# Low parts of split weights written by GpSimd instead of VectorE beside four attention stages

### What is the reference?

```python
# first block
x = x + hybrid_mixer(rms_norm(x))     # differential attention + forgetting attention, gates, w_o
x = x + hier_moe(rms_norm(x))         # 32 experts
x = rms_norm(x)
# second block
x = x + rms_norm(hybrid_mixer_2(rms_norm(x)))   # native sparse attention + mLSTM, w_out
x = x + rms_norm(memory_cross_attention(rms_norm(x), rms_norm(mem)))
x = x + rms_norm(swiglu_ffn(rms_norm(x)))
```

### Which lines change?

GpSimd gets a copy of the function that writes low parts, and VectorE's list of steps no longer calls its own in the four attention stages. In the differential stage GpSimd writes 8 low parts, in the forgetting stage 6 (between the masked rows), in the sparse stage 3, in the mLSTM stage 2 (after the masked rows of heads 1 and 2): 19 of 128 x 2048. The other low parts stay with VectorE.

```diff
+            def ge_lead_to(p):
+                for n in range(ge_led[0], p + 1):
+                    e, ks, cs, last, _ = pieces[n]
+                    hi, lo = piece(n)
+                    for w in ge_at(("high", n)):
+                        ge.wait_ge(*w)
+                    ge.tensor_tensor(lo, loaded(e)[:, ks, cs], hi.bitcast(F32), ALU.subtract).then_inc(
+                        *ge_done("weights low by pool", ("low", n), *([("entry used", e)] if last else [])))
+                ge_led[0] = p + 1
+
+            def ve_left(p):
+                pass
+
+            def ve_leads_from(p):
+                led[0] = p
...
             def ve_diff():
-                beats = beside_diff(ve_lead, ve_keep)
+                beats = beside_diff(ve_left, ve_keep)
...
                 go_on(beats)
+                ve_leads_from(jobs["gb0"][1])
                 S.close("ve", "diff")
...
             def ve_fox():
-                beats, tick = beside_fox(ve_lead, no_gate), ticker(HEADS, ve_diff_head)
+                beats, tick = beside_fox(ve_left, no_gate), ticker(HEADS, ve_diff_head)
...
+            def ge_diff():
+                ge_led[0] = jobs["dv"][1]
+                ge_lead_to(jobs["ga0"][0])
+                S.close("ge", "diff")
+
             def ge_fox():
                 for w in ge_at(*S.ends("diff")):
                     ge.wait_ge(*w)
+                lows = (jobs["ga0"][1], jobs["ga1"][0], jobs["gb1"][0], jobs["gb0"][0])
                 for p in range(4):
                     for m in range(2):
                         if p > 1:
                             for w in ge_at(("max", "fs", 4 * (p - 2) + 3, m)):
                                 ge.wait_ge(*w)
                         ge_row("f", 2 * p + m, NB1[p % 2][m])
+                    ge_lead_to(lows[p])
                 S.close("ge", "fox")
...
             def ve_nsa():
-                beats = beside(ve_lead, ("mqk", ve_conv, 4, 2), ("mv", ve_keep("mv", by_columns(mv)), 8, 1), at=2)
+                beats = beside(ve_left, ("mqk", ve_conv, 4, 2), ("mv", ve_keep("mv", by_columns(mv)), 8, 1), at=2)
...
+            def ge_nsa():
+                ge_led[0] = jobs["mv"][0]
+                ge_lead_to(jobs["og"][0])
+                S.close("ge", "nsa")
+
             def ge_ml():
...
                     ge_row("m", h, NB3[h % 2])
+                    if h in (1, 2):
+                        ge_lead_to(jobs["og"][1] if h == 1 else jobs["wout0"][0])
...
             def ve_ml():
-                beats = beside(ve_lead, ("og", lambda c: None, 4, 2))
+                beats = beside(ve_left, ("og", lambda c: None, 4, 2))
```

More of the change, by code:

```diff
@@ L629, in sp_used_jobs @@
                     sp_used(*sorted({pieces[p][0] for p in jobs[job]}))
-            led = [0, 0]
+            led, ge_led = [0, 0], [0]
             def ve_lead_to(p):
@@ L3235, in ve_nsa @@
                 go_on(beats)
+                ve_leads_from(jobs["wout0"][1])
                 S.close("ve", "nsa")
@@ L4150, in gpsimd @@
                 ge_start()
+                ge_diff()
                 ge_fox()
@@ L4156, in gpsimd @@
                 ge_combine()
+                ge_nsa()
                 ge_ml()
```

### Where does the old version spend its time?

How to read it: one execution, slowest core, us unless ns; L and a number is a source line. 1 busy time by engine, 2 the same in 40 slices (tenths; PEclk the granted TensorE clock), 3 DMA queues, 4 the chain that set the end, 5 groups by cost and what they waited for, 6 DMA issues and landing times.

```text
span 1783.4 us, 24947 instructions
## 1 busy us (share of the span) xinstructions
PE 1735.3 (97%) x10361; PEld 1304.4 (73%) x10361; DVE 889.9 (50%) x1845; ACT 619.7 (35%) x1095; POOL 126.0 (7%) x82
## 2 busy tenths in 40 slices
PE   8999999999999999999999999999999999999998
PEld 6878777887655555555578867667888888888786
DVE  4455455454366555655553676664734622222323
ACT  4434365424111111111153457554624522222222
POOL 1000110221000000000000000001101100000121
PEclk9999999999999999999999999999999999999999
DMA  8412100468999999999945402014421142213201
GB/s 298 160 48 76 67 24 24 158 251 322 407 414 424 424 424 424 424 424 424 418 175 210 144 22 69 2 47 168 148 74 60 49 153 94 95 48 141 95 24 48
DMA packets 81805, 334.55 MB, mean 188 GB/s; under 512 B 6263, under 2 KB 16119, under 8 KB 64792
## 3 DMA queue, kind: packets, MB, share of 16 engines
q1 hardware_dynamic: 78056, 326.09, 46.8%
q0 software_dynamic: 2336, 4.20, 0.7%
q10 hardware_dynamic: 1296, 2.62, 0.4%
HBM read 326.60 MB, written 10.49 MB: 189 GB/s over the span
## 4 chain that ended last, share of the span: by engine, by line
PE 86%; DVE 6%; DMA 3%; ACT 3%; issue 2%; POOL 0%; DVEq 0%; POOLq 0%; ACTq 0%
PE ps L566 81%; DMA otf<-in_w 2%; PE ps L1013 1%; PE ps L3127 1%; DVE splitr L641 1%; PE ps L848 1%; PE ps L2257 1%; PE ps L2302 1%; DVE xf L3518 1%; DVE arenaf L3209 1%; ACT splitr L652 1%; DMA arenaf<-in_w_out 0%; ACT arenaf L1002 0%; DVE arenaf L3227 0%; DMA xf<-in_x 0%
## 5 line engine op out<-in xcount | busy, mean ns | idle before, releaser
L566 PE MATMUL ps<-hr,splitr 128*128 128x512 f32 (+1 forms) x2784 | 572.1, 364 | 2.5 <-DVE hr L902 1.3
L566 PEld LDWEIGHTS ps<-hr,splitr 128*128 128x128 f32 x2784 | 470.0, 190 | 84.1 <-issue 5.2
L566 PE MATMUL ps<-splitr,hr 128*128 128x512 f32 (+1 forms) x1488 | 274.5, 343 | 1.6 <-DVE splitr L641 0.8
L566 PEld LDWEIGHTS ps<-splitr,hr 128*128 128x128 f32 x1488 | 234.1, 190 | 35.1 <-DVE splitr L641 1.2
L641 DVE TENSOR_TENSOR splitr<-ring,splitr 128x2048 fp32r<-128x2048 f32 x60 | 140.5, 2343 | 204.6 <-ACT splitr L652 204.6
L2374 DVE TENSOR_TENSOR xf<-xf,ps 128x512 f32<-128x512 f32 x248 | 153.5, 681 | 54.4 <-PE ps L566 54.2
L566 PE MATMUL ps<-arenaf 128*64 128x256 f32 (+7 forms) x1376 | 173.2, 363 | 4.0 <-ACT arenaf L823 1.7
L652 ACT CAST splitr<-ring 128x2048 fp32r<-128x2048 f32 x60 | 114.2, 1905 | 135.5 <-PE ps L566 135.5
L2328 ACT ACTIVATE junkr<-ps,arenaf 64x512 fp32r<-64x512 f32 x62 | 42.3, 682 | 292.7 <-PE ps L566 291.9
L566 PEld LDWEIGHTS ps<-arenaf 128*64 128x64 f32 (+2 forms) x1376 | 106.0, 151 | 44.8 <-issue 13.7
L641 DVE TENSOR_TENSOR splitr<-arenaf,splitr 128x2048 fp32r<-128x2048 f32 x27 | 62.4, 2310 | 102.4 <-ACT splitr L652 102.4
(11 more groups left out here) (429 smaller groups left out, 1954.2 us busy)
## 6 DMA issues: line engine op xcount, KB each, us to landing
ring<-in_w SPq DMA_DIRECT2D x22, 2048.0 KB, 22.9
arenaf<-in_w SPq DMA_DIRECT2D x22, 2048.0 KB, 21.8
splitf<-in_w SPq DMA_DIRECT2D x20, 2048.0 KB, 22.7
hf<-in_w SPq DMA_DIRECT2D x20, 2048.0 KB, 22.7
otf<-in_w SPq DMA_DIRECT2D x11, 2048.0 KB, 22.8
ring<-in_w_in SPq DMA_DIRECT2D x10, 2048.0 KB, 10.5
ring<-in_w_gate_up SPq DMA_DIRECT2D x7, 2048.0 KB, 7.8
arenaf<-in_w_in SPq DMA_DIRECT2D x4, 2048.0 KB, 8.6
```

What stands on the lines that cost most here:

```text
L566: return te.matmul(out, lhsT, rhs, start=start, stop=stop)
```

### What were the times without the change?

| what | before |
|---|---|
| median of 3 runs | 1785.67 us (1782.95 to 1788.99) |
| span of the profiled execution | 1783.4 us |
| TensorE busy | 1735.3 us (97%) |
| VectorE busy | 889.9 us (50%) |
| ScalarE busy | 619.7 us (35%) |
| GpSimd busy | 126.0 us (7%) |
| differential stage and forgetting stage | about 95 to 190 us and 190 to 308 us of the span |
| sparse stage and mLSTM stage | about 1020 to 1143 us and 1143 to 1215 us |

### What did the forecast say?

TensorE, close to full, bounds any gain by its 13.6 us idle. Shorter queues give 5 to 6 us, VectorE hold-ups take back 2 to 3: some 2.5 us gained, 1785.7 to 1783.2; predicted 1783 us, range 1777 to 1789.

### What happened to the run time?

Slower: a run takes 0.63% more time than it did.

The changed kernel is slower: 1797.18 us (median of 5 runs, 1794.05 to 1801.30) against 1786.59 us (5 runs, 1782.95 to 1789.03); the ratio is 1.0063, with a 95% interval of 1.0047 to 1.0078. The span of the profiled execution went from 1783.4 to 1795.4 us, by 12.0 us, so the two traces show a loss of this size.

The account below looks back on a forecast made before the run.

Parts of the forecast that it names:

- The step that failed: VectorE's two-input operations in the attention stop up to 4.6 us behind some GpSimd low parts, giving back 2 to 3 us.
- the bound of a gain: TensorE's idle time beside the attention stages, 2.7 and 10.9 us, 13.6 in all, most of it softmax waits.
- The gain that was expected: Attention units no longer queue behind VectorE's low parts: three sparse places at about 1.5 us, two forgetting under 1; 5 to 6 us.
- GpSimd's later low parts: Each low part ready about 2.3 us later after its high part; nearly all slack with two buffers of some 14 us.
- the masked rows of the last forgetting heads: Made at 262.94, they now queue behind a low part until about 272 us, about when needed.
- Its strongest way to the other side: 19 passes each stop a softmax unit 2.7 us, a fifth reaches TensorE: loses 10 us, about 1796; slower by over 0.3%: 0.14.

### Why was the prediction wrong?

The prediction was 1783 us, a gain of 2.5 us; the kernel took 1797.18 us, a loss of 0.63% (0.47 to 0.78%).

**The main cause.** While GpSimd writes a low part, VectorE stands still at its next operation of certain kinds until GpSimd's pass of 4.5 us has ended. In the sparse stage this happens three times on the path to TensorE: an operation on 8 numbers per partition took 3.05, 2.98 and 2.88 us instead of 0.17, each ending 0.03 us after GpSimd's pass. TensorE's waits behind it grew from 0.72, 0.66 and 0.67 to 3.60, 3.47 and 3.37 us, 8.4 us in all, and its clock fell after the first two for another 3.1 us. With only these three low parts moved, the kernel before lost as much as by the whole change (ratio 1.0062, 1.0041 to 1.0084); with these three given back to VectorE, the other 16 cost nothing that could be measured (0.9997, 0.9983 to 1.0011). That the slower products behind the waits belong to the waits is read from the traces, not tested by itself.

**The step that failed** is the sentence that VectorE's "own two-input operations in the attention will now stop up to 4.6 us behind some low parts, which I take to give back 2 to 3 us". The mechanism was read rightly, from one VectorE subtraction beside a GpSimd pass that took 5.00 us instead of 2.29; its size in the sparse stage, 11.5 us with the clock, was four to six times what I gave it. I put one price on the hold-ups of all four stages, as if each were worth a small fraction of itself. They cost nothing that shows in three of them and their whole length in the fourth: some 21 us of hold-ups beside the differential and the forgetting stage left TensorE as full as before (236.1 against 235.3 us busy of 238), and one of 3.4 us in the mLSTM stage left the length of that stage as it was (51.5 us from its first masked row to the first low part of the mixed rows, before and after), while 8.4 us in the sparse stage came out as 8.4 us of TensorE's waits.

**Why the stages differ** was there to be read before. In the first two, TensorE has products of the next projection between nearly all steps, and 2.7 of 238 us idle; a late softmax finds it busy. In the sparse stage the projections' products stand in four of nine steps, none of them at the compressed units, and TensorE was idle for 10.9 us of the 195 that this stage and the mLSTM stage take, 7.5 of them in 13 waits for VectorE's normalization in the sparse stage. I used these 10.9 us as the bound of a gain; a wait that is already there also warns that the next delay of the same engine may come through in full, as it did here.

**Which operations stop** was mis-stated too: not only those with two inputs. The one that stopped, on 128x8, has a single tensor input, and so has the one on 128x2 that took 3.40 us instead of 0.17 when GpSimd's pass was moved a unit later. One with scores from PSUM kept its time inside a pass: the bias added to 128x124 scores from 1048.26 on took 0.64 us, as before. The Trainium skill, in SBUF — State Buffer, "Who interferes with whom", has this as an exclusive lock of a port pair that VectorE's operations with two inputs in SBUF, and `tensor_scalar` in its two-port mode, share with GpSimd; whichever comes first keeps it for its whole instruction. The ends 0.03 us apart agree with "the other fully blocks"; in which mode an operation ran, no run here shows.

**The gain that was expected.** The prediction gave 5 to 6 us for units that no longer queue behind a low part on VectorE: three places in the sparse stage at 1.5 us and two in the forgetting stage at under 1 us. The sparse stage gave 1.0 us at the place it was read from: a wait of 1.52 us for VectorE's normalization became 0.52. At the like places of the next two head pairs that wait was 0.43 us in the kernel before already, with the low part in front of it, and stayed 0.43. So one place was taken for three, and a subtraction that leaves the stream shortens a wait only down to what the normalization itself takes. For the first two stages no gain is shown: their end came 0.4 us sooner in this pair of traces, but in the four traces with these 14 low parts on GpSimd it lies anywhere from 314.93 to 319.77, and in the two without at 317.20 and 319.02.

**The rest held.** The prediction gave GpSimd's later low parts no price, and no product waited for one, though a pass takes 2.3 us longer than the subtraction on VectorE. It expected the masked rows of the last forgetting heads late but in time: they moved from 262.94 to 270.46 and delayed no softmax. Its strongest way to the other side, that each pass stops a softmax unit by 2.7 us and a fifth of that reaches TensorE, was priced at 1796 us, almost the time that came. That is chance: it spread the loss over all 19 passes, and the runs put it into three.

### What carries over to other kernels?

Before giving an idle GpSimd elementwise work out of SBUF, look at what VectorE does during each pass, not at how idle GpSimd is: such a pass can hold VectorE up for as long as it lasts, and a 0.17 us operation then takes 3 us. Price the hold-up by stage: where TensorE had other products to do it cost nothing that shows; where TensorE already waited for VectorE it counted in full, and a slower clock behind the longer wait can add to it. Here cutting the pass into quarters or starting it one unit later did not help (ratios 1.0075, 1.0051 to 1.0099, and 1.0063, 1.0038 to 1.0088), so in that stage the low part belongs on VectorE, where each of the three takes 2.29 us.

### What did the runs show of the hardware that I had not expected?

- How small an operation can be and still stop: beside a GpSimd pass, a product of two inputs with one number per partition each took up to 4.35 us instead of 0.16 (at 75.58), and an operation with one tensor input of 2 numbers per partition took 3.40 us instead of 0.17. The like operation on one number per partition kept its 0.15 us (at 155.41, in the pass from 153.65 to 158.24).
- GpSimd hardly suffers: its passes took 4.5 to 4.7 us in all 19 places. Cut into quarters the same pass took 5.38 us, the two engines taking turns, and VectorE's chain lost 2.6 us instead of 2.9.
- After TensorE had waited 3.60 and 3.47 us, the granted clock was 0.66 and 0.67 as a mean over the 5 us behind, a mixture of its levels of 1.2 and 2.4 GHz; after 3.37 us, with the same work around, it stayed at 1.00. With only the three sparse low parts moved, the same 20 products took 2.61 us instead of 1.52 behind a wait of 3.38 us, and with the passes in quarters 1.52 us behind 3.27 but 2.70 behind 3.06. So the length of the wait alone does not decide it; what does, these runs don't show.
